# One 384-column operand in layer 1's up step, its second half folded in by ScalarE and VectorE

### Which function is being tuned?

```python
gate = jax.nn.softmax(best_s, axis=-1)
act = jax.nn.gelu(jnp.einsum('td,thkd->thk', tb, expert_u[idx]).astype(jnp.float32),
                  approximate=False)
w = (gate * act).astype(tb.dtype)
return jnp.einsum('thk,thkd->td', w, expert_v[idx])
```

### What was edited?

In layer 1 the tokens' high and low parts become one operand of 384 columns, so that high x high and high x low are one multiplication into two halves of a PSUM bank. The low x high products go on top of the first half, as before; the last of them stands ahead of the last 384-column one. ScalarE copies the second half to SBUF (upper), VectorE adds it to the first half (actT), and the gelu reads actT in place. VectorE makes the low part of the first matrix right behind this addition, for one turn on, where it did so at the end of its step for two turns on. ScalarE's work on a gathered row goes behind the gelu. Layer 0 is unchanged.

```diff
--- before.py
+++ after.py
@@ -329,6 +329,7 @@
         idxB = sb("idxB", [P, 3, 192], on=first)
         actB = sb("actB", [P, 2, 192], on=first)
         wB = sb("wB", [P, 2, 384], F32R, on=first)
+        upper = sb("upper", [P, 2, 192], on=first)
         whB, wlB = wB[:, :, 0:192], wB[:, :, 192:384]
         first.close()
 
@@ -430,6 +431,7 @@
         hot_eq, hot_times = sem("hot_eq"), sem("hot_times")
         hot_ready, gate_ps, gate_ready = sem("hot_ready"), sem("gate_ps"), sem("gate_ready")
         uhi_ready, ulo_ready, vhi_ready, vlo_ready = sem("uhi_ready"), sem("ulo_ready"), sem("vhi_ready"), sem("vlo_ready")
+        upper_ready, a_whole = sem("upper_ready"), sem("a_whole")
         a_ready, act_ready, w_ready, y_ready, y_col = (
             sem("a_ready"), sem("act_ready"), sem("w_ready"), sem("y_ready"), sem("y_col"))
         gidx_ready, dot_ready, gw_ready, acc_done = sem("gidx_ready"), sem("dot_ready"), sem("gw_ready"), sem("acc_done")
@@ -1085,12 +1087,24 @@
 
                         pe.wait_ge(ulo_ready, i * RING + (ub + k + 1))
                         hi, lo_ = ehi[:, k % 2, :], elo[:, v % RING, 0:DM]
-                        for c in range(KD):
-                            s_ = slice(c * P, (c + 1) * P)
-                            o = ps[:, 6 + k % 2, 0:D]
-                            mm(o, hi[:, s_], h2[:, c, 0, :], c == 0, False)
-                            mm(o, hi[:, s_], h2[:, c, 1, :], False, False)
-                            last = mm(o, lo_[:, s_], h2[:, c, 0, :], False, c == KD - 1)
+                        o = ps[:, 6 + k % 2, 0:D]
+                        if l:
+
+                            for c in range(KD):
+                                s_ = slice(c * P, (c + 1) * P)
+                                pair = h2[:, c, :, :].rearrange("p a t -> p (a t)")
+                                last = mm(ps[:, 6 + k % 2, 0:2 * D], hi[:, s_], pair, c == 0, c == KD - 1)
+                                if c < KD - 1:
+                                    mm(o, lo_[:, s_], h2[:, c, 0, :], False, False)
+                                    if c == KD - 2:
+                                        s_ = slice((c + 1) * P, (c + 2) * P)
+                                        mm(o, lo_[:, s_], h2[:, c + 1, 0, :], False, False)
+                        else:
+                            for c in range(KD):
+                                s_ = slice(c * P, (c + 1) * P)
+                                mm(o, hi[:, s_], h2[:, c, 0, :], c == 0, False)
+                                mm(o, hi[:, s_], h2[:, c, 1, :], False, False)
+                                last = mm(o, lo_[:, s_], h2[:, c, 0, :], False, c == KD - 1)
                         last.then_inc(a_ready, 1)
 
                     def down(k, i, end=False):
@@ -1491,15 +1505,22 @@
                                        ).then_inc(vhi_ready, 1)
                         if not l:
                             gathered(k, i)
-                        elif k % 2 == 0:
-                            gathered(k // 2, i)
 
                         act.wait_ge(a_ready, i * RING + (ub + k + 1))
 
-                        count(act, w_ready, i * RING + (ub + k - 1))
-                        act.activation(actT[:, k % 2, :], ps[:, 6 + k % 2, 0:dense_tokens(l)], ACT.Gelu).then_inc(act_ready, 1)
-                        if ahead:
-                            u_high(k + 2, i)
+                        if l:
+                            act.activation(upper[:, k % 2, :], ps[:, 6 + k % 2, 192:384], ACT.Copy).then_inc(upper_ready, 1)
+                            if ahead:
+                                u_high(k + 2, i)
+                            act.wait_ge(a_whole, i * RING + (k + 1))
+                            act.activation(actT[:, k % 2, :], actT[:, k % 2, :], ACT.Gelu).then_inc(act_ready, 1)
+                            if k % 2 == 0:
+                                gathered(k // 2, i)
+                        else:
+                            count(act, w_ready, i * RING + (ub + k - 1))
+                            act.activation(actT[:, k % 2, :], ps[:, 6 + k % 2, 0:dense_tokens(l)], ACT.Gelu).then_inc(act_ready, 1)
+                            if ahead:
+                                u_high(k + 2, i)
 
                     with act.Fori(0, NK // RING - 1) as i:
                         own.loop(i, turn)
@@ -1959,7 +1980,13 @@
                     v.memset(yg[:, :], 0.0).then_inc(acc_zero, 1)
                     per, gn = gathers(l) * RING // NK, gathers_before(l)
                     u_low(0, 0)
-                    u_low(1, 0)
+                    if not l:
+                        u_low(1, 0)
+
+                    def whole(k, i):
+
+                        dve.wait_ge(upper_ready, i * RING + (k + 1))
+                        v.tensor_tensor(actT[:, k % 2, :], ps[:, 6 + k % 2, 0:192], upper[:, k % 2, :], ALU.add).then_inc(a_whole, 1)
 
                     def dot(n, i):
 
@@ -1981,6 +2008,10 @@
 
                     def step(k, i, ahead, first=0):
                         b, k = k % 2, first + k
+                        if l:
+                            whole(k, i)
+                            if ahead:
+                                u_low(k + 1, i)
                         if not l:
                             dot(k, i)
                         elif k % 2 == 0:
@@ -2010,7 +2041,7 @@
                         for t_, to in parts:
                             last = v.tensor_tensor(wl[:, b, to], actT[:, b, t_], wh[:, b, t_].bitcast(F32), ALU.subtract)
                         last.then_inc(w_ready, 1)
-                        if ahead:
+                        if ahead and not l:
                             u_low(k + 2, i)
 
                     def turns(first, n):
@@ -2031,7 +2062,7 @@
                             at_end = NEAR + BACK * (q + 1) == NK
                             turns(NEAR + BACK * q, BACK // RING - at_end)
                     for k in range(RING):
-                        step(k, 0, k < 2, NK - RING)
+                        step(k, 0, k < (RING - 1 if l else 2), NK - RING)
                     dve.wait_ge(y_ready, l + 1)
                     v.tensor_copy(yout[:, 1, :], ps[:, 2:4, :].rearrange("p b d -> p (b d)")).then_inc(y_copied, 1)
                     dve.wait_ge(x_low_back, 16 * (l + 1))
```

### What did one profiled run look like?

One profiled execution on the slowest core, in us unless ns is written; L12 is line 12 of the kernel. 1 busy time (PEld: TensorE's weight loads), 2 busy tenths in 40 slices (PEclk: granted clock), 3 DMA queues, 4 the chain that ended last, 5 costly groups with the idle time before them and its releaser, 6 DMA issues.

```text
span 3219.9 us, 49255 instructions
## 1 busy us (share of the span) xinstructions
PE 2907.5 (90%) x17089; PEld 2405.6 (75%) x17089; DVE 2261.6 (70%) x4424; ACT 1332.8 (41%) x2254; POOL 200.1 (6%) x238
## 2 busy tenths in 40 slices
PE   7999999864789999999999998977891899999998
PEld 5655544553679999999999997766780788888887
DVE  3264442869987777777777776366439988888887
ACT  3122221122974444444444443131311966666664
POOL 0000000000001111111111110000000000001010
PEclk8999999775999999999999999998995999999999
DMA  5522112724247878878777775133241188888886
GB/s 229 193 85 80 64 66 78 274 95 177 98 171 250 290 263 284 288 255 293 249 253 257 248 252 188 63 112 102 90 144 41 48 321 315 315 317 314 315 313 222
DMA packets 164476, 645.09 MB, mean 200 GB/s; under 512 B 15616, under 2 KB 49568, under 8 KB 125216
## 3 DMA queue, kind: packets, MB, share of 16 engines
q1 hardware_dynamic: 135520, 434.15, 38.8%
q0 software_dynamic: 28864, 209.76, 17.7%
HBM read 624.02 MB, written 19.79 MB: 200 GB/s over the span
## 4 chain that ended last, share of the span: by engine, by line
PE 79%; DVE 12%; ACT 7%; DMA 1%; issue 1%; POOL 0%; SPq 0%; ACTq 0%; DVEq 0%
PE ps L694 78%; ACT hot L1450 3%; DVE topi L1861 1%; DVE topi L1869 1%; DVE sc L1863 1%; ACT spill L1442 1%; ACT gateA L1439 1%; DVE top L1858 1%; DVE top L1866 1%; ACT gateB L1436 1%; PE ps L802 0%; DVE besti L1869 0%; DVE eq L1905 0%; DVE eq L1901 0%; DVE cand L1863 0%
## 5 line engine op out<-in xcount | busy, mean ns | idle before, releaser
L694 PE MATMUL ps<-h2a,ehi 128*128 128x384 f32 x2048 | 521.7, 335 | 1.4 <-DVE elo L1956 1.4
L1490 ACT ACTIVATE ehi<-ring 128x1024 fp32r<-128x1024 f32 x256 | 271.5, 1060 | 359.9 <-PE ps L694 359.5
L1991 DVE TENSOR_TENSOR elo<-ring,ehi 128x1024 fp32r<-128x1024 f32 x256 | 313.1, 1223 | 104.5 <-ACT ehi L1490 104.5
L694 PEld LDWEIGHTS ps<-h2a,ehi 128*128 128x128 f32 x2048 | 373.0, 188 | 11.7 <-DVE elo L1956 1.9
L694 PE MATMUL ps<-h2b,ehi 128*128 128x192 f32 x2048 | 349.6, 274 | 1.8 <-DVE elo L1956 1.8
L694 PE MATMUL ps<-h2a,elo 128*128 128x384 f32 x1024 | 343.7, 336 | 0.0
L694 PEld LDWEIGHTS ps<-h2b,ehi 128*128 128x128 f32 x2048 | 322.5, 193 | 13.2 <-DVE elo L1956 2.1
L1956 DVE TENSOR_TENSOR elo<-ring,ehi 128x1024 fp32r<-128x1024 f32 x256 | 311.9, 1219 | 12.4 <-ACT ehi L1463 12.4
L694 PE MATMUL ps<-hT,ring 128*128 128x512 f32 (+1 forms) x896 | 308.3, 503 | 0.0
L677 POOL DMA_INDIRECT gbuf<-in_expert_rows,gidx x192 | 183.4, 955 | 1788.6 <-DVE yg L1979 1651.4
L694 PE MATMUL ps<-h2b,elo 128*128 128x192 f32 x1024 | 282.4, 276 | 0.0
(11 more groups left out here) (326 smaller groups left out, 4518.0 us busy)
## 6 DMA issues: line engine op xcount, KB each, us to landing
ring<-in_experts SPq DMA_DIRECT2D x512, 512.0 KB, 5.2
ring<-in_w_mod SPq DMA_DIRECT2D x48, 1024.0 KB, 7.6
ring<-in_w_side SPq DMA_DIRECT2D x24, 1024.0 KB, 5.0
ring<-in_w_front SPq DMA_DIRECT2D x12, 1024.0 KB, 7.3
ring<-in_w_merge SPq DMA_DIRECT2D x16, 768.0 KB, 4.3
ring<-in_w_q SPq DMA_DIRECT2D x12, 1024.0 KB, 4.8
gate_scratch<-spill SPq DMA_DIRECT2D x48, 256.0 KB, 2.0
gateA<-gate_scratch SPq DMA_DIRECT2D x4, 3072.0 KB, 21.4
```

The lines of the kernel that those rows point to most:

```text
L694: return pe.matmul(out, w, x, start=start, stop=stop, **k)
L1490: act.activation(ehi[:, 2 + k % 2, :], ring[:, (u + k) % RING, DM:2 * DM], ACT.Copy).then_inc(vhi_ready, 1)
L1991: v.tensor_tensor(elo[:, r, DM:2 * DM], ring[:, r, DM:2 * DM], ehi[:, 2 + b, :].bitcast(F32), ALU.subtract).then_inc(vlo_ready, 1)
```

### What were the times without the change?

| | us |
|---|---|
| time, median of 3 | 3216.91 |
| profiled execution, its own time | 3221.7 |
| its span | 3219.9 |
| TensorE busy (PE) | 2907.5 (90%) |
| VectorE busy (DVE) | 2261.6 (70%) |
| ScalarE busy (ACT) | 1332.8 (41%) |
| chain that ended last, by engine | PE 79%, DVE 12%, ACT 7% |
| within layer 1's expert stage, 2600 to 2900 us: PE busy | 300.0 of 300 |
| the same: DVE busy | 269.2 of 300 |
| the same: ACT busy | 190.5 of 300 |
| the same: granted TensorE clock, DMA share | 1.00, 0.89 |
| one turn there | 4.96 |

### Did it help?

Change in run time: +0.63%.

The changed kernel takes 3238.32 us (median of 4 runs, 3234.93 to 3241.67) against 3217.72 us of the kernel before, run beside it: a ratio of 1.0063, 95% interval 1.0051 to 1.0076. It is slower, by 16 to 24 us.

The account below looks back on a forecast made before the run. A loop through both engines was taken to bound layer 1's turn: 4.82 + 0.15 + 4.60 + 0.68 = 10.25 us for two turns. Its 20 us price, cut to 17, gave 3234 us, 8 times in 10 between 3208 and 3252.

Parts of the forecast that it names:

- a loop over two turns: Layer 1's expert stage: VectorE's step, hand-over to TensorE, down and up step, ScalarE's copy; 10.25 us, or 5.12 a turn.
- TensorE would save 0.36 us of a 4.96 us turn: Layer 1's up step on TensorE: 2.30 us with the 384-column operand instead of 2.66, so TensorE's own turn becomes 4.60 us.
- VectorE had little room: VectorE's step in layer 1: already 4.54 us with almost no wait; the addition adds about 0.28, making 4.82 us.
- hand-over 0.15: From VectorE's split weights to TensorE's down step: about 0.15 us, estimated from the other hand-over.
- hand-over through ScalarE 0.68: From up step's end to VectorE's addition: ScalarE starts after 0.19 us, copies for 0.33, hands over in 0.16.
- The price: Slowdown of layer 1's 127 turns by waits between TensorE and VectorE: 0.13 us a turn, 17 us.
- The raw sum: The price over 127 turns before any allowance for hand-overs counted too long: 0.16 us a turn, 20 us.
- The way to the other side: Layer 1: hand-overs overlap with work, VectorE's own 4.82 us sets the turn, 3199 us; faster by over 0.2% had chance 0.2.

### Why was the prediction right, and which of its sizes were off?

The forecast was 3234 us with 0.68 on slower; the kernel took 3238.3 us against 3217.7. The main cause of the slowdown is a loop over two turns that the new order of VectorE's work creates. The addition opens VectorE's step and waits for TensorE's whole up step and ScalarE's copy of it; TensorE's down step waits for the weights that VectorE makes at the very end of that same step. Its next up step stands behind this down step, and the addition two turns on waits for that one, which closes the loop. Changing only VectorE's order (addition and gather work behind the two subtractions, all work kept) took the time from 3238.3 to 3190.0 us.

- *TensorE would save 0.36 us of a 4.96 us turn.* Right. The wide operand alone, with copy and addition left out, took 3165.7 us, a turn of 4.574 us against 4.969: 0.395 less, a little more than forecast. In the changed kernel the up step went from 2.66 to 2.29 us. Of its 24 multiplications and weight loads 8 are gone, and a pair of one 384-column and one 192-column multiplication takes 0.284 us, where three of 192 columns took 0.333. By the Trainium skill (TensorE: Matmul & The Clock Gate, section LDWEIGHTS) a weight load takes its number of columns / 1.2 in ns, an estimate of 107 ns for 128 columns. This case's trace is near it, as multiplications of 192 columns start every 0.111 us, with a load between each two; no run shows by itself that the load sets this distance.
- *VectorE had little room: its step would grow from 4.54 to 4.82 us.* Right. From one addition to the next without a wait there are 4.81 us in the changed kernel (2802.82 to 2807.63), and with the better order, where VectorE alone sets the turn, 4.75. The page PSUM — Partial Sum Buffer of the Trainium skill (section Specifications (TRN2)) says that a VectorE instruction may take at most one tensor input from PSUM, which would be why ScalarE has to copy one half first; no run here shows it.
- *Neither engine alone sets the turn, but a loop: VectorE's step 4.82, hand-over 0.15, TensorE 4.60, hand-over through ScalarE 0.68, together 10.25 us for two turns.* Right: two turns read from the changed kernel's trace have 10.14 us, as 4.85, 0.05, then 5.24 from the start of the down step to the next addition, where 5.28 was summed; the mean of the stage is 10.18. TensorE waits for the split weights and VectorE for ScalarE's copy in every other turn each (48 and 49 times in 98 turns). A loop over two turns that holds one step of each engine must pass on half of whatever is added to either. It does: one more addition on VectorE, 0.28 us, made the turn 0.125 us longer, the up step at 192 columns again, 0.37 us more on TensorE, made it 0.184 us longer.
- *The price: 0.13 us a turn, 17 us.* The traces have 0.122 us a turn, 15.5 us in the stage; the medians of the launches have 20.6 us, with 16 to 24 by the interval. The raw sum had given 0.16 a turn, 20 us, cut to 0.13 because the hand-overs might be counted too long. They were: the one to TensorE, estimated at 0.15 us, was 0.05, and the one from ScalarE's copy to the addition, taken as 0.16, was 0.03. The down step went the other way: in all 98 turns read it took 2.37 to 2.44 us, some 0.10 more than the 2.30 taken for it, which the prediction hadn't seen. That the medians' 20.6 us equal the raw sum is no support for it, as the stage shows 15.5.
- *The way to the other side: VectorE's own 4.82 us sets the turn, 3199 us.* It did not happen in the changed kernel, but the kernel with VectorE's instructions reordered is this case: 4.75 us a turn and 3190.0 us, 9 us less than the 3199 foreseen, which is 0.07 us a turn.

In one sum, by turns: the wide operand gives TensorE 0.395 us (4.969 to 4.574). VectorE's longer step takes back 0.179 (to 4.753), and the loop 0.338 more (to 5.091). The expected gain was all there and was lost twice, the larger part to the order of instructions. The Trainium skill (Perfetto Trace Analysis, section Identifying the Most-Contended Engine) calls the engine with the highest occupancy the most contended one, to be optimized first, and judges TensorE by its share of peak work and by how busy its weight loads are. In the changed kernel VectorE was busy for 278.7 of 300 us and TensorE's weight loads for 240.1, so this points at VectorE. The runs agree in part: 0.28 us more on VectorE made the turn 0.125 us longer and not 0.28, and reordering it, with no work taken off, gave 48 us. The same page's section Optimization Strategy says to follow the gaps of an engine to what releases them, and this trace agrees: the gaps of TensorE end on VectorE's weights, and those of VectorE on ScalarE's copy.

### What carries over to other kernels?

When a change adds a dependence between two engines that already feed each other, write down the closed paths and count how many turns each spans, as well as each engine's sum of work: here both engines needed less than 4.85 us, and the turn was 5.09. VectorE stood idle for 0.6 us in front of the addition in every other turn, with a subtraction behind it that was ready to run. The wait for another engine's newest result belongs as late in the step as its consumer allows, with work that depends on nothing new ahead of it. A small cost added to one engine on purpose tells a loop from a bottleneck: all of it shows if that engine sets the turn, half of it in a loop over two turns.

### What did the runs show of the hardware?

A down step whose weights come late takes some 2.40 us, and one whose weights are there takes 2.30 to 2.32. The difference lies in its first pair of 512-column multiplications. In the changed kernel all 98 down steps read took the longer time, also the 49 for which the timeline marks no wait of the multiplication itself. From the first pair's start to the second's there are 0.57 us:

```profile
2807.72 0.72 PE L696 MATMUL ps<-ehi,wB 128*128 128x512 f32 x2 [0.58 <-DVE wB L2042]
2808.29 0.63 PE L696 MATMUL ps<-elo,wB 128*128 128x512 f32 x2
```

In the kernel without copy and addition, where none had to wait, there are 0.46:

```profile
2802.12 0.63 PE L696 MATMUL ps<-ehi,wB 128*128 128x512 f32 x2
...
2802.58 0.62 PE L696 MATMUL ps<-elo,wB 128*128 128x512 f32 x2
```

The kernel with the up step at 192 columns again has both kinds, 0.49 and 0.57 us:

```profile
2801.33 0.65 PE L696 MATMUL ps<-ehi,wB 128*128 128x512 f32 x2
2801.82 0.62 PE L696 MATMUL ps<-elo,wB 128*128 128x512 f32 x2
...
2806.79 0.73 PE L696 MATMUL ps<-ehi,wB 128*128 128x512 f32 x2 [0.33 <-DVE wB L2042]
2807.36 0.63 PE L696 MATMUL ps<-elo,wB 128*128 128x512 f32 x2
```

So weights that come late cost 0.08 to 0.11 us beyond the wait itself. That the first weight load is no longer hidden behind earlier work would fit it, and was not tested.

The DMA engines carried 343 GB/s at 0.94 of their time in the kernel without copy and addition, with TensorE never waiting for them (ScalarE did, for 10.1 of 500 us), where 315 GB/s at 0.88 or 0.89 in the kernel before might have been taken for a limit.
